# Rows of an expert pair selected by matrix products instead of scatter and loads; clearing stores, group norm and mLSTM order moved

### What does this kernel compute?

```python
def even_mixer(...):
    ...
    mu = jnp.mean(ya, axis=-1, keepdims=True)
    var = jnp.mean(jnp.square(ya - mu), axis=-1, keepdims=True)
    ya = ((ya - mu) * lax.rsqrt(var + GN_EPS)).reshape(B, S, RET_WIDTH) * gn_gain.astype(jnp.float32)
    ya = jax.nn.silu(ga) * ya.astype(x.dtype)
    ...
def hierarchical_moe(x, w_coarse, b_coarse, w_fine, b_fine, w_gate, w_up, w_down):
    ...
    expert_id = (g_idx * EXPERTS_PER_GROUP + top_idx).reshape(-1)
    order = jnp.argsort(expert_id)
    tok = order // TOP_K
    sizes = jnp.bincount(expert_id, length=N_EXPERTS).astype(jnp.int32)
    xs = xt[tok]
    hid = jax.nn.silu(lax.ragged_dot(xs, w_gate, sizes)) * lax.ragged_dot(xs, w_up, sizes)
    ys = lax.ragged_dot(hid, w_down, sizes) * gate.reshape(-1)[order][:, None].astype(x.dtype)
    out = jax.ops.segment_sum(ys, tok, num_segments=T)
...
def mlstm_direction(q, k, v, ig, f_pre):
    ...
    s_intra = jnp.einsum('bhnld,bhnsd->bhnls', q, k) * jnp.exp(dmat - m_t[..., None])
    a_inter = jnp.exp(inter - m_t)
    num = a_inter[..., None] * jnp.einsum('bhnld,bhnde->bhnle', q, c_prev) + jnp.einsum('bhnls,bhnse->bhnle', s_intra, v)
    den = a_inter * jnp.einsum('bhnld,bhnd->bhnl', q, n_prev) + jnp.sum(s_intra, axis=-1)
    out = num / jnp.maximum(jnp.abs(den), jnp.exp(-m_t))[..., None]
```

### What does the change do?

- The rows of a pair are no longer scattered and loaded. VectorE compares the slot of every row and choice with 128 places, which gives a matrix of ones and zeros per row tile, and TensorE multiplies the rows by it: 32 products of 128x128 where there were 8 transposes. They give the turned rows directly. After each pair VectorE takes 128 off the slots and makes the next matrix.
- Scatter and loads through DRAM remain only for the rows beyond 64 of an expert, when there are any.
- The clearing stores of `xs_dram` and `image_dram` go from ScalarE's queue at the start to GpSimd's, behind the first three weights; that of `ys_dram` waits until ScalarE has copied the first part.
- Group norm: statistics of a head are taken by `bn_stats` when it is copied out, the gain goes into the gate beforehand, and the tail is `bn_aggr`, `rsqrt`, one operation per tile and head, and the gate. The transposes for window attention stand ahead of the phase.
- mLSTM on VectorE: `exponents(h + 1)` comes after `weights(h)` and `read_out(h - 1)` instead of ahead of them.

```diff
--- before.py
+++ after.py
@@ pe_even
-    E.phase()
     n0 = E.n
     pe_transposes(E, tasks[2 * RH:])
+    E.phase()
     E.wait_evacuated(n0, E.n)
     pe_attention(E, K.window)
@@ act_even
-    s.wait_ge(K.rows_zero, 1)
-    per = 8
-    parts = NOV * SB // per
-    s.dma_start(K.ys_dram[NE * SB:, :].rearrange("(p r) d -> p r d", r=per),
-                m.zero[0:parts].unsqueeze(1).to_broadcast([parts, per, D])).then_inc(K.rows_stored, 16)
-    s.dma_start(K.image_dram.rearrange("r p d -> p r d"), m.zero.unsqueeze(1).to_broadcast([P, 10, D])).then_inc(K.images_cleared, 16)
-    per = SLOTS // P
-    s.dma_start(K.xs_dram.rearrange("(p r) d -> p r d", r=per), m.zero.unsqueeze(1).to_broadcast([P, per, D])).then_inc(K.rows_cleared, 16)
     copy_out(E, tile_out(K.xT, 0))
     for i in range(len(EVEN_PARTS)):
         for t in range(T):
             if i == 0 and t + 1 < T:
                 copy_out(E, tile_out(K.xT, t + 1))
             even_part_out(E, i, t)
+        if i == 0:
+            s.wait_ge(K.rows_zero, 1)
+            per = 8
+            parts = NOV * SB // per
+            s.dma_start(K.ys_dram[NE * SB:, :].rearrange("(p r) d -> p r d", r=per),
+                        m.zero[0:parts].unsqueeze(1).to_broadcast([parts, per, D])).then_inc(K.rows_stored, 16)
...
     E.n += (T + 1) * RH
-    E.phase()
     copy_out(E, rope_out(m)[2 * RH:])
+    E.phase()
     act_attention(E, K.window)
@@ dve_even
-    E.wait_evacuated(E.n - 8, E.n)
-
-    ya = m.mix[:, :, 0:512].rearrange("p t (h d) -> p t h d", h=RH)
-    sq = m.sq.rearrange("p (t h) d -> p t h d", t=T)
-    mu, var, rs = (m.gst[:, i, :].rearrange("p (t h) -> p t h", t=T) for i in range(3))
-    E.link(v.reduce_sum(mu, ya, AX))
-    E.link(v.tensor_scalar(mu, mu, 1.0 / P, None, ALU.mult))
-    for t in range(T):
-        ins = v.tensor_tensor(ya[:, t], ya[:, t], mu[:, t].unsqueeze(2).to_broadcast([P, RH, P]), ALU.subtract)
+            E.wait_evacuated(n, n + 1)
+            for t in range(T):
+                ins = v.bn_stats(m.sq[:, t * RH + h - 1, 0:6], m.mix[:, t, P * (h - 1):P * h])
+            E.link(ins)
+        if h == 1:
+            v.wait_ge(K.gate_ready, 1)
+            for t in range(T):
+                ins = v.tensor_tensor(m.ga[:, t], m.ga[:, t], m.gn, ALU.mult)
+            E.link(ins)
+    for i in range(T * RH):
+        ins = v.bn_aggr(m.sq[:, i, 6:8], m.sq[:, i, 0:6])
     E.link(ins)
-    for t in range(T):
-        ins = v.tensor_tensor(sq[:, t], ya[:, t], ya[:, t], ALU.mult)
+    E.link(v.tensor_scalar(m.sq[:, :, 7], m.sq[:, :, 7], EPS, None, ALU.add))
+    dve_rsqrt(E, m.gst[:, 0, :], m.sq[:, :, 7], m.gst[:, 1, :])
+    for t in range(T):
+        for h in range(RH):
+            i = t * RH + h
+            ya = m.mix[:, t, P * h:P * h + P]
+            ins = v.tensor_scalar(ya, ya, m.sq[:, i, 6:7], m.gst[:, 0, i:i + 1], ALU.subtract, ALU.mult)
     E.link(ins)
-    E.link(v.reduce_sum(var, sq, AX))
-    E.link(v.tensor_scalar(var, var, 1.0 / P, EPS, ALU.mult, ALU.add))
-    dve_rsqrt(E, rs, var, mu)
-    for t in range(T):
-        ins = v.tensor_tensor(ya[:, t], ya[:, t], rs[:, t].unsqueeze(2).to_broadcast([P, RH, P]), ALU.mult)
-    E.link(ins)
-    for t in range(T):
-        ins = v.tensor_tensor(m.mix[:, t, 0:512], m.mix[:, t, 0:512], m.gn, ALU.mult)
-    E.link(ins)
-    v.wait_ge(K.gate_ready, 1)
     E.link(v.tensor_tensor(m.mix[:, :, 0:512], m.mix[:, :, 0:512], m.ga, ALU.mult))
+    E.n += WQ + WKV
     E.phase()
@@ moe_views
+    m.sel, m.also = (m.xs[:, T * PAIR * i:T * PAIR * (i + 1)].rearrange("p (t s) -> p t s", t=T) for i in range(2))
+    m.place, m.places = A(2, T), A(PAIR)
@@
+def moe_select(E, banks):
+
+    K, m = E.K, E.K.moe
+    out = []
+    for k in range(KD):
+        for t in range(T):
+            mm = E.eng.matmul(banks[k // 4][:, PAIR * (k % 4):PAIR * (k % 4) + PAIR], m.xp[:, t, P * k:P * k + P], m.sel[:, t, :],
+                              start=(t == 0), stop=(t == T - 1))
+        out.append(mm)
+    return out
@@ pe_moe
-    xs0 = 16 * PAIRS * layer
+    xs0 = 16 * (PAIRS + 1) * layer
+    pe.wait_ge(K.x_permuted, layer + 1)
...
     def rows(n, count):
         pe.wait_ge(K.xs_loaded, count)
         E.wait_bank(n)
         E.wait_bank(n + 1)
-        out = moe_rows(E, (E.bank(n), E.bank(n + 1)))
+        out = moe_select(E, (E.bank(n), E.bank(n + 1)))
@@ act_moe
-    s.wait_ge(K.x_scattered, 16 * 2 * T * (layer + 1))
-
-    def rows(n, pair=None):
+
+    def rows(n):
         E.wait_filled(n)
         E.evacuated(s.activation(m.xsT[:, 0:4, :].rearrange("p k t -> p (k t)"), E.bank(n), ACT.Copy), n)
-        if pair is not None:
-            E.wait_filled(n + 1)
-            load_rows(E, pair * 2, K.xs_loaded)
@@ dve_moe
+    L(v.tensor_copy(m.place, o2))
+
+    def select():
+        for k, dst in enumerate((m.sel, m.also)):
+            ins = v.tensor_tensor(dst, m.places.unsqueeze(1).to_broadcast([P, T, PAIR]), m.place[:, k].unsqueeze(2).to_broadcast([P, T, PAIR]), ALU.is_equal)
+        L(ins)
+        v.tensor_scalar(m.place, m.place, -float(PAIR), None, ALU.add)
+        v.tensor_tensor(m.sel, m.sel, m.also, ALU.add).then_inc(K.xs_loaded, 16)
+
+    select()
...
     def rows(n):
         E.wait_filled(n)
         E.evacuated(v.tensor_copy(m.xsT[:, 4:8, :].rearrange("p k t -> p (k t)"), E.bank(n)), n)
+        select()
@@ pool_moe
-    for k in range(2):
-        for t in range(T):
-            g.indirect_dma_start(out=K.xs_dram, out_offset=bass.IndirectOffsetOnAxis(ap=m.slot.bitcast(U32)[:, k, t:t + 1], axis=0),
-                                 in_=m.xp[:, t, :], in_offset=None).then_inc(K.x_scattered, 16)
...
     with g.If(some > 0):
+        for k in range(2):
+            for t in range(T):
+                g.indirect_dma_start(out=K.xs_dram, out_offset=bass.IndirectOffsetOnAxis(ap=m.slot.bitcast(U32)[:, k, t:t + 1], axis=0),
+                                     in_=m.xp[:, t, :], in_offset=None).then_inc(V.scattered, 16)
@@ pool_even
+    g.wait_ge(K.rows_zero, 1)
+    for r in range(RING):
+        g.wait_ge(K.w_loaded[r], 16)
+    per = SLOTS // P
+    g.dma_start(K.xs_dram.rearrange("(p r) d -> p r d", r=per), m.zero.unsqueeze(1).to_broadcast([P, per, D])).then_inc(K.rows_cleared, 16)
+    g.dma_start(K.image_dram.rearrange("r p d -> p r d"), m.zero.unsqueeze(1).to_broadcast([P, 10, D])).then_inc(K.images_cleared, 16)
@@ dve_mlstm
     for h in range(MLH):
-        n = E.n
-        if h + 1 < MLH:
-            exponents(h + 1)
         weights(h, first)
         if h:
             read_out(h - 1, values)
-        first, values = n, E.n
+        first = E.n
+        if h + 1 < MLH:
+            exponents(h + 1)
+        values = E.n
         E.n += 2
```

More of the change, by code:

```diff
@@ L715, in act_even @@
     E.n += (T + 1) * RH
+    copy_out(E, rope_out(m)[2 * RH:])
     E.phase()
-    copy_out(E, rope_out(m)[2 * RH:])
     act_attention(E, K.window)
@@ L1182, in hidden @@
         E.evacuated(s.activation(m.hidT[:, 2:4, :].rearrange("p k t -> p (k t)"), E.bank(n)[:, 0:2 * PAIR], ACT.Copy), n)
-    load_rows(E, 0, K.xs_loaded)
-    rows(E.n, 1)
+    rows(E.n)
     E.n += 6
@@ L1189, in act_moe @@
     silu(n + 1, 1)
-    rows(n + 2, 2)
+    rows(n + 2)
     hidden(n + 7)
@@ L1197, in act_moe @@
         silu(n + 1, 1)
-        rows(n + 2, j + 3)
+        rows(n + 2)
         y(n + 4, j, j * 16 + stored(layer, 0))
@@ L1220, in act_moe @@
     with s.If(some > 0):
+        s.wait_ge(V.scattered, 16 * 2 * T)
         load_rows(E, NE, V.xs)
@@ L1365, in dve_moe @@
     with v.Fori(0, PAIRS - 2) as j:
-        E.begin_loop(j, 8, 0)
+        E.begin_loop(j, 8, 1)
         n = E.n
@@ L1450, in pool_moe @@
     E.n += 6 + 8 * PAIRS + 2
-    g.wait_ge(K.x_scattered, 16 * 2 * T * (layer + 1))
     g.wait_ge(K.more_used, 3 * PAIRS * (layer + 1))
@@ L1494, in pool_even @@
     r = K.moe
-    for dst, src in ((r.iota, d.c_iota), (r.iotag, d.c_iotag), (r.iotaj, d.c_iotaj)):
+    for dst, src in ((r.iota, d.c_iota), (r.iotag, d.c_iotag), (r.iotaj, d.c_iotaj), (r.places, d.c_places)):
         g.dma_start(dst, src).then_inc(K.moe_loaded, 16)
@@ L2685, in bass_two_block_kernel @@
      d.norm_out_w_2, d.c_ident, d.c_ones, d.c_before, d.c_upto, d.c_since, d.c_cos128, d.c_sin128, d.c_cos64,
-     d.c_sin64, d.c_dpos, d.c_dneg, d.c_mask, d.c_feat, d.c_sequence, d.c_iota, d.c_iotag, d.c_iotaj,
+     d.c_sin64, d.c_dpos, d.c_dneg, d.c_mask, d.c_feat, d.c_sequence, d.c_iota, d.c_iotag, d.c_iotaj, d.c_places,
      d.c_near, d.c_levels_up, d.c_levels_down) = args
@@ L2689, in bass_two_block_kernel @@
     K.d, K.out, K.rope_count = d, out, 0
-    K.CONSTS, K.EVEN_DMAS, K.MOE_DMAS, K.GD_DMAS = 4, 9, (7, 11), 2 + GCT
+    K.CONSTS, K.EVEN_DMAS, K.MOE_DMAS, K.GD_DMAS = 4, 9, (8, 12), 2 + GCT
     K.phases = dict(pe=0, act=0, dve=0, pool=0)
@@ L2767, in bass_two_block_kernel @@
         K.xs_loaded = sem("xs_loaded")
-        K.x_scattered = sem("x_scattered")
         K.x_permuted = sem("x_permuted")
@@ L2814, in bass_two_block_kernel @@
```

(2 more changed lines are left out.)

### Where does the old version spend its time?

One profiled execution on the slowest core, in us unless ns is written; L12 is line 12 of the kernel. 1 busy time (PEld: TensorE's weight loads), 2 busy tenths in 40 slices (PEclk: granted clock), 3 DMA queues, 4 the chain that ended last, 5 costly groups with the idle time before them and its releaser, 6 DMA issues.

```text
span 3183.9 us, 25704 instructions
## 1 busy us (share of the span) xinstructions
PE 2591.0 (81%) x9900; PEld 1361.0 (43%) x9900; DVE 884.8 (28%) x2069; ACT 387.8 (12%) x774; POOL 125.8 (4%) x220
## 2 busy tenths in 40 slices
PE   5978867777749588787828897875998999999998
PEld 2547422222214333222213654535885465444443
DVE  0435411111124511111152514456442314210003
ACT  1114100000000100000000412021111001100000
POOL 1000000000010100000011000101110000000000
PEclk9997979999979799899968995787887999999999
DMA  9310289999980589999945020002212230212220
GB/s 393 122 53 9 102 333 428 428 428 428 429 359 14 210 371 429 427 429 428 428 177 109 18 76 0 15 0 47 55 34 106 93 126 33 74 59 78 79 79 27
DMA packets 135413, 599.75 MB, mean 188 GB/s; under 512 B 27051, under 2 KB 49818, under 8 KB 110623
## 3 DMA queue, kind: packets, MB, share of 16 engines
q1 hardware_dynamic: 109552, 505.27, 39.7%
q10 hardware_dynamic: 14703, 55.84, 4.3%
q0 software_dynamic: 11072, 37.46, 3.8%
HBM read 542.13 MB, written 56.40 MB: 188 GB/s over the span
## 4 chain that ended last, share of the span: by engine, by line
PE 60%; DMA 22%; DVE 10%; issue 3%; ACT 1%; PEld 1%; POOL 1%; SPq 1%; PEldq 0%; POOLq 0%; DVEq 0%; ACTq 0%
PE products L209 10%; PE products L2425 10%; DMA ring<-in_expert_w_up_dram 9%; DMA arena<-in_expert_w_down_dram 8%; PE products L972 7%; PE products L2521 6%; PE products L602 5%; PE products L991 4%; PE products L161 3%; PE products L1910 2%; PE products L426 2%; PE products L409 1%; PE products L1979 1%; PE products L2000 1%; DMA ring<-in_w_in_even_dram 1%
## 5 line engine op out<-in xcount | busy, mean ns | idle before, releaser
L209 PE MATMUL products<-ring,xT 128*128 128x512 f32 (+3 forms) x960 | 377.5, 556 | 15.7 <-DVE arena L176 9.4
L972 PE MATMUL products<-arena 128*64 128x512 f32 x992 | 268.6, 686 | 94.0 <-issue 88.8
L972 PE MATMUL products<-ring,arena 128*64 128x512 f32 x1056 | 261.6, 638 | 70.9 <-issue 38.6
L2425 PE MATMUL products<-xT,ring 128*128 128x512 f32 x640 | 280.1, 598 | 3.8 <-issue 2.1
L209 PEld LDWEIGHTS products<-ring,xT 128*128 128x128 f32 x960 | 179.1, 199 | 211.6 <-issue 200.0
L1337 DVE TENSOR_TENSOR arena<-arena,products 64x512 f32<-64x512 f32 x64 | 66.5, 1039 | 651.3 <-ACT arena L1171 651.3
L991 PE MATMUL products<-ring,arena 128*64 128x512 f32 x480 | 213.9, 599 | 32.9 <-DMA arena<-in_expert_w_down_dram 32.8
L991 PE MATMUL products<-arena 128*64 128x512 f32 x544 | 228.3, 598 | 3.4 <-DMA arena<-in_expert_w_down_dram 2.2
L2521 PE MATMUL products<-ring,arena 128*128 128x512 f32 x512 | 223.5, 597 | 2.8 <-DVE arena L2547 2.3
L161 PE MATMUL products<-ident,arena 128*128 128x128 f32 (+2 forms) x660 | 98.7, 314 | 141.2 <-DVEq L1421 69.8
L972 PEld LDWEIGHTS products<-ring,arena 128*64 128x64 f32 x1056 | 94.8, 146 | 235.5 <-issue 235.5
(11 more groups left out here) (392 smaller groups left out, 2609.5 us busy)
## 6 DMA issues: line engine op xcount, KB each, us to landing
ring<-in_expert_w_gate_dram SPq DMA_DIRECT2D x34, 2048.0 KB, 18.7
arena<-in_expert_w_down_dram SPq DMA_DIRECT2D x34, 2048.0 KB, 23.6
ring<-in_expert_w_up_dram SPq DMA_DIRECT2D x32, 2048.0 KB, 23.3
arena<-in_expert_w_up_dram SPq DMA_DIRECT2D x32, 2048.0 KB, 18.9
arena<-in_expert_w_gate_dram SPq DMA_DIRECT2D x30, 2048.0 KB, 13.8
ring<-in_expert_w_down_dram SPq DMA_DIRECT2D x30, 2048.0 KB, 19.4
ring<-in_w_ff_dram SPq DMA_DIRECT2D x16, 2048.0 KB, 8.4
arena<-slot_rows ACTq DMA_DIRECT2D x32, 512.0 KB, 10.2
```

What stands on the lines that cost most here:

```text
L209: mm = E.eng.matmul(E.bank(n)[:, 0:width], xT[:, k, P * t:P * t + P], w[:, k, 0:width], start=(k == 0), stop=(k == KD - 1))
L972: out.append(E.eng.matmul(bank[SB * i:SB * i + SB, :], m.xsT[:, k, SB * u:SB * u + SB], w[:, k, :], start=(k == 0), stop=(k == KD - 1)))
L2425: mm = E.eng.matmul(E.bank(n)[:, 0:tokens], w[:, k, P * c:P * c + P], xT[:, k, :], start=(k == 0), stop=(k == KD - 1))
```

### What were the times without the change?

| | before |
|---|---|
| median of 3 runs | 3189.13 us (3187.05 to 3193.5) |
| profiled execution | 3185.88 us, span 3183.9 us |
| mean granted TensorE clock | 0.889 |
| PE, DVE, ACT, POOL busy | 2591.0 (81%), 884.8 (28%), 387.8 (12%), 125.8 us (4%) |
| DMA moved | 599.75 MB |
| chain that ended last | PE 60%, DMA 22%, DVE 10%, issue 3% |
| first expert product, layer 0 and 1 | 424.24 and 1112.78 us |
| down products of successive pairs (L991) start | 490.98, 522.91, 554.69, 586.56 us |

### Did it help?

The kernel now needs 3.0% less time.

The changed kernel takes 3092.27 us (median of 4 runs, 3089.57 to 3098.38) beside 3190.78 us before (3187.05 to 3193.5): a ratio of 0.9695, 95% interval 0.9677 to 0.9713, or 98.5 us less. The profiled execution is the slowest of the four (3098.38 us), and that of before (3185.88 us) is faster than all four timed runs of before, so the two traces differ by 87.4 us of span only (3183.9 and 3096.5).

What follows compares the result with a forecast made beforehand. Different things bound each stretch, with DMA limiting the pairs and PE nearly tying. Savings 17 + 14 + 22 + 26 + 21 = 100 us took 3189 to 3089, set at 3093 as several terms were upper ends; range 3060 to 3130 us.

Steps and rivals of the forecast that it cites:

- the start: Kernel start: with the two big clearing stores behind the weights, the first product comes some 17 us earlier.
- the group norm: Group norm: per-head statistics, shorter tail operations and transposes ahead of the phase save 14 us of PE idling and transposes.
- the start of the expert layers: Each expert layer's start: comparisons, selection and a copy replace scatter and load, saving 11 us per layer, 22 in all.
- their pairs: Expert pairs: one of two row transfers goes, so 31.86 us becomes 31.0 a pair, saving 26 us over 30 pairs.
- mLSTM: mLSTM: most PE waits of 18.3 and 6 us for weights behind the next head's exponents go, saving 21 us.
- 4 were taken off: Whole kernel: 3089 us was raised to 3093 because several terms were upper ends.
- the allowance for the PE: Expert pairs: PE work of 29.3 us plus small gaps nearly ties with DMA's 30.6, so 31.0 was taken.
- The rival: Expert pairs: all four groups at 8.79 us make a PE-bound 36 us pair, kernel 3245 us; slower by over 0.2%: 0.03.

### Why was the prediction right, and where its steps missed?

The forecast was 3093 us and the measured time 3092.27. That they lie 1 us apart is luck. The steps were 17 us at the start, 14 from the group norm, 22 at the start of the expert layers, 26 in their pairs and 21 in mLSTM: 100 us, of which 4 were taken off. The traces show 3.8, 6.0, 19.9, 32.8 and 22.1 us, 84.6 in all, and 2.7 us elsewhere. The medians differ by 98.5 us, 11 more than the traces, since the profiled execution of before was a fast one and that of after the slowest. The start and the group norm were 21 us too large, and what filled the gap were 7 us more than forecast in the pairs, the 4 taken off, the 2.7 elsewhere and these 11. By ratios of medians it is the same picture: 59 us for the selection, of which 48 were forecast, and 26 for mLSTM, of which 21 were.

**The main cause.** Selecting a pair's rows by products took scatter and loads through DRAM away. With the selection alone undone the kernel took 3151.22 us, a ratio of 0.9879 to the kernel before where the change has 0.9695: 59 of the 98.5 us, give or take 8. The traces of before and after show 52.7 us of it: 19.9 at the start of the two expert layers and 32.8 in their pairs. The mLSTM order is the second cause: with it alone undone the kernel took 3121.5 us, 26 us by the ratios, and the traces show 22.1. The new group norm was never undone by itself; what it gave is read from the traces alone.

**The pairs: mechanism right, size too small.** The step was that DMA limits a pair (31.86 us), that one of two row transfers, 1.29 us of DMA time, goes, and that the PE, with 29.3 us of work, would come close and hold the pair at 31.0 instead of 30.6: 26 us saved. The pair fell to 30.61 us, the DMA limit, and 32.8 us were saved. The missed term is the allowance for the PE. Its granted clock in the pairs rose to 1.00 from 0.95 and 0.91 in the two layers, so all four groups of a pair run at 7.0 to 7.4 us, and where weights are ahead the PE alone makes a pair in 28.9 us (down groups at 447.27, 476.13 and 504.97). Over all 32 pairs 32.8 us are 1.0 a pair and not the 1.25 of the steady part: in layer 0 the third down group came 101.4 us after the first expert product, and 98.7 before, for the selections add PE time before DMA sets the pace. A window of the pairs before (us, busy us and count of PE, PEld, DVE, ACT and POOL, granted clock, DMA share, GB/s):

```profile
500.00:850.00 350.00, 269.27 (x1188) 101.50 (x1188) 41.67 (x55) 29.93 (x55) 0.00 (x0) 0.95 1.01 428
```

Rows of the profile after:

```profile
512.52 7.11 PE L981 MATMUL products<-arena 128*64 128x512 f32 x32
...
519.98 7.09 PE L981 MATMUL products<-ring,arena 128*64 128x512 f32 x32 [0.35 <-issue]
...
527.00 7.41 PE L970 MATMUL products<-arena 128*128 128x128 f32 x64
```

That it is traffic and not the missing wait for rows was shown by adding a 512 KB load per pair whose data nobody uses: the pair went back to 31.89 us and the kernel took 3125.45 us, 30 us more by the ratios. The Trainium skill, page "DMA: Bandwidth & Descriptors", section "Where 436 GB/s comes from", gives the ports of the 16 DMA engines a ceiling of 435 GB/s. This case's traces agree in that they stay just under it, at 428 to 429 GB/s with and without the load; that the ports are what holds them there no run here shows.

**The rival did not come.** The way to slower was that all groups run at 8.79 us, the slower clock, so that the PE sets a pair at 36 us and the kernel 3245 us. (From 31.86 to 36 us are 4.1 us and not the 4.3 of its sum, which changes nothing.) The opposite happened: with the added products in time that the PE had waited for weights, it was busy 336 of 350 us in a window of the pairs instead of 269, and its clock was 1.00 instead of 0.95.

**The layers' start: right.** Forecast 11 us for each layer, measured 10.9 and 9.0. Once the slots are there VectorE makes the matrix in 2.1 us (390.50 to 392.58), and the selection takes 10.09 us, where the later ones take 7.34 at the full clock; the PE had waited 7.26 us ahead of it:

```profile
390.22 0.17 DVE L1312 CAST arena<-arena 128x8 int32<-128x8 f32 x1
...
390.50 1.29 DVE L1317 TENSOR_TENSOR arena<-arena 128x512 f32<-128x512 f32 x2
...
392.64 10.09 PE L970 MATMUL products<-arena 128*128 128x128 f32 x64 [7.26 <-DVE arena L1320]
```

**mLSTM: right.** Forecast 21 us from the PE's waits of 18.3 and 6 us for weights that VectorE formed behind the next head's exponents, measured 22.1. Of 24.3 us of such waits 1.7 are left. The third wait before (in all, times, longest):

```profile
PE products L1707 <- DVE arena L1816: 6.0, 1, 6.0
```

and the one that is left after:

```profile
PE products L1729 <- DVE arena L1838: 1.7, 1, 1.7
```

**The start: missed.** The step was 17 us from moving two big stores behind the first weights, and no row gave this size. The first product of the projection came only 11.0 us earlier (36.56 to 25.59 us), and 7.2 us of that were lost again: 3.8 us remain. The stores had not taken 17 us: up to 34.6 us, when the first weight was there, ScalarE's queue, which carried them and the smaller third store, had 37.0% of the time of the DMA engines, which makes 12.8 us. The row of before (packets, MB, share):

```profile
q10 hardware_dynamic: 1301, 5.27, 37.0%
```

Without them the engines are still busy until the first weight is there at 23.6 us, as GpSimd's queue moves 2.89 MB of constants and gains meanwhile. And the step read the PE's wait and not who waits for the end of the moved stores. VectorE may not write the tile that holds their zeros before they end; that end moved from 90 to 115 us, the PE waited 4.9 us for VectorE's rotations, and its clock was 0.91 on average from 120 to 140 us. With the stores back at the start the first retention product came 4.5 us later than in the change; with the zeros in another tile and the wait further on it came 6.4 us earlier.

**The group norm: missed.** The step was 14 us, and it put what the change does to the work behind at nothing. The stretch itself shortened by 16.0 us: from the last retention product to the first window scores 27.9 us became 11.9 (223.66 to 251.58, 219.86 to 231.72). But the window attention and what follows it up to the output projection took 77.0 us instead of 67.0, at a mean clock of 0.65 in the attention where before had 0.90. Six microseconds are left. The windows of before (columns as above), the attention and what follows it:

```profile
251.00:302.00 51.00, 45.58 (x261) 36.41 (x262) 35.06 (x70) 30.98 (x96) 0.00 (x0) 0.90 0.00 1
302.00:319.00 17.00, 15.35 (x79) 14.76 (x77) 3.61 (x6) 3.69 (x7) 4.45 (x7) 0.60 0.14 27
```

The same operations run in the attention at a lower granted clock. This is not one odd execution: of the six kernels that have this group norm and these transposes (the change, and those with the selection undone, the mLSTM order undone, the stores back, the zeros elsewhere, the loads added), five took 76.9 to 77.1 us from the first window scores to the output projection, each in its one trace, and the sixth, with the added loads, 70.9 us. The kernel before was traced once. What sets the clock there is not settled. With the transposes behind the phase again the stretch took 73.4 us, but began 6.3 us later, and the kernel took 3096.35 us. With each transpose made three times, so that the PE does not wait ahead of the attention, it took 75.7 us and the kernel 3099.77 us: the attention began at the full clock, the PE then idled while VectorE and ScalarE did the first head's softmax, and the clock fell to 0.50 there and again behind the attention. Neither gained.

### What carries over to other kernels?

Where DMA sets the pace and the PE waits, work moved from DMA to the PE is free as long as the PE's own time per step stays below that of DMA: here 7.3 us of products per pair replaced one 512 KB load, the PE's time of 28.9 us stayed below the 30.6 of DMA, and the gain was that load's share of the DMA engines, 1.25 us a pair. Before a store or load is moved later, look for everyone who waits for its end, and for its source tile too. Before a gain ahead of sparse PE work is counted, read the granted clock of the stretch behind it.

### What did the runs show of the hardware?

- The granted clock stayed at 0.50, the lower of its two levels (1.2 GHz), for 42 us of window attention (231 to 273 us) in the change. The PE had waited 7.6 us ahead of it, and was busy throughout from 243 us by the profile, which models the ends of products; the same group of score products took 4.56 us there and 2.35 us after the rise. In the kernel with an added load per pair, which runs the same operations with the same spacing until then, the clock was 1.00 from 255 us. By the means of the windows, an estimate, it rose 21 us after the first scores there and 44 us after them in the change. The Trainium skill, page "TensorE: Matmul & The Clock Gate", Part 1, says that the lower clock is the default and activity releases it, and that the point of release varies between runs, by some 500 ns in its example. That it varies agrees with these traces, but by 23 us and not by 500 ns. That activity releases it does not show in this stretch: the windows of the change below (columns as above) have the PE busy 6.00 of 6 us at 0.50. Where the page and these traces differ, the measurement decides.

```profile
243.00:249.00 6.00, 6.00 (x17) 4.26 (x18) 1.45 (x5) 3.82 (x12) 0.00 (x0) 0.50 0.00 0
...
255.00:261.00 6.00, 6.00 (x16) 3.82 (x16) 2.06 (x5) 0.00 (x0) 0.00 (x0) 0.50 0.00 0
```

- A DMA load that nobody reads, on another queue than the weights, costs a DMA-bound loop its full share: a pair took 31.89 instead of 30.61 us with 512 KB more, 1.28 us, as one of two such transfers had by the queue's share before (1.29 us).
